# Attention probabilities transposed by a DMA in place of TensorE, in a hybrid attention and convolution layer

**Trace summary.** One profiled execution on the slowest core, in us unless ns is written; L12 is line 12 of the kernel. 1 busy time (PEld: TensorE's weight loads), 2 busy tenths in 40 slices (PEclk: granted clock), 3 DMA queues, 4 the chain that ended last, 5 costly groups with the idle time before them and its releaser, 6 DMA issues.

```text
span 713.4 us, 11521 instructions; the slowest of 8 cores (707.0 to 713.4 us)
## 1 busy us (share of the span) xinstructions
PE 558.3 (78%) x3874; PEld 288.3 (40%) x3874; DVE 502.7 (70%) x746; ACT 283.3 (40%) x647; POOL 60.1 (8%) x96
## 2 busy tenths in 40 slices
PE   0111115399999999999999999999979299999980
PEld 0111112145444467455655555554434044444430
DVE  4000001079999999999998999999994547468773
ACT  1111111144211374428776968996561126012111
POOL 5211113010000000000000000010110000000000
PEclk9999999589999999999999999999998699999995
DMA  8999999979545851356098363389688941174312
GB/s 142 191 188 188 191 186 198 174 221 181 84 67 99 153 87 31 66 109 104 8 156 135 60 115 64 53 130 169 110 105 48 248 144 60 59 236 178 119 59 118
DMA packets 22297, 89.78 MB, mean 126 GB/s; under 512 B 4288, under 2 KB 5472, under 8 KB 15712
## 3 DMA queue, kind: packets, MB, share of 16 engines
q0 software_dynamic: 13840, 76.58, 58.0%
q1 hardware_dynamic: 8400, 12.46, 5.8%
HBM read 139.00 MB, written 8.79 MB: 207 GB/s over the span
## 4 chain that ended last, share of the span: by engine, by line
PE 59%; DMA 23%; issue 8%; DVE 7%; ACT 1%; POOL 1%; DVEq 0%; POOLq 0%; ACTq 0%
PE psf L646 35%; PE psf L828 14%; DMA wb<-wada 14%; DMA woutb<-wout 5%; DVE vT L1055 4%; DMA wres<-wslabs 3%; PE psf L690 2%; PE psf L742 2%; PE psf L763 2%; PE psf L776 1%; PE psf L751 1%; PE psf L657 1%; DVE vT L1164 1%; DVE vT L1102 1%; DVE vT L1169 0%
## 5 line engine op out<-in xcount | busy, mean ns | idle before, releaser
L1055 DVE SCALAR_TENSOR_TENSOR vT<-uT,cpk,vT 128x512 f32<-128x512 f32 (+1 forms) x390 | 317.2, 867 | 5.3 <-ACT vT L892 1.0
L646 PE MATMUL psf<-hT,wb 128*128 128x512 bf16 (+1 forms) x1344 | 262.1, 350 | 0.3 <-DVE gateT L1041 0.3
L646 PEld LDWEIGHTS psf<-hT,wb 128*128 128x128 bf16 x1344 | 115.7, 98 | 129.2 <-issue 0.7
L646 PE MATMUL psf<-chl,wb 128*128 128x2 bf16 x768 | 23.4, 164 | 103.1 <-DMA wb<-wada 103.1
L994 DVE COPY mtmp<-psf 128x2 f32<-128x2 f32 x16 | 2.5, 159 | 115.9 <-PE psf L646 115.9
L845 ACT ACTIVATE hT<-xst,modT,s1T 128x640 bf16<-128x640 f32 (+1 forms) x32 | 26.5, 862 | 115.1 <-DVE s1T L999 77.7
L828 PE MATMUL psf<-woutb,sgcT 128*128 128x512 bf16 x256 | 62.4, 387 | 9.1 <-DMA woutb<-wout 9.1
L646 PEld LDWEIGHTS psf<-chl,wb 128*128 128x128 bf16 x768 | 22.4, 101 | 107.8 <-issue 106.4
L828 PE MATMUL psf<-woutb,yTa 128*128 128x512 bf16 x256 | 62.4, 387 | 4.4 <-DMA woutb<-wout 4.1
L905 ACT ACTIVATE P<-psf,nm 128x161 f32<-128x161 f32 x128 | 48.8, 394 | 9.9 <-DVE nm L1063 9.3
L963 ACT ACTIVATE sq<-vT,nmean 128x2048 bf16<-128x2048 f32 x8 | 16.0, 2000 | 85.4 <-DVE nmean L1152 85.4
(11 more groups left out here) (101 smaller groups left out, 566.3 us busy)
## 6 DMA issues: line engine op xcount, KB each, us to landing
wb<-wada POOLq DMA_DIRECT2D x24, 1024.0 KB, 20.7
wb<-wslabs POOLq DMA_DIRECT2D x19, 1024.0 KB, 8.6
woutb<-wout POOLq DMA_DIRECT2D x16, 512.0 KB, 10.2
vT<-xs SPq DMA_DIRECT2D x8, 1024.0 KB, 11.1
out<-vT POOLq DMA_DIRECT2D x8, 1024.0 KB, 4.3
xst<-xT POOLq DMA_DIRECT2D x8, 640.0 KB, 24.5
xst<-xT POOLq DMA_DIRECT2D x8, 512.0 KB, 29.3
wres<-wslabs POOLq DMA_DIRECT2D x2, 1024.0 KB, 26.2
```

Of the source, the lines that this page charges most:

```text
L646: ins = e.matmul(out, lhsT=l, rhs=r, start=(i == 0), stop=(i == len(pairs) - 1))
L1055: e.scalar_tensor_tensor(out=acc[:, lo:lo + n], in0=ub[:, 2 + j + lo:2 + j + lo + n], scalar=cpk[:, C_CW + r * 31 + j:C_CW + r * 31 + j + ...
```

**Timings so far.**

- time, three runs: 735.34, 714.48, 737.69 us (median 735.34)
- profiled execution: 714.96 us, span of the slowest core 713.4 us
- spans of all cores: 707.0 to 713.4 us, granted clock 0.955 to 0.962
- PE (TensorE) busy: 558.3 us (78%)
- DVE (VectorE) busy: 502.7 us (70%)
- ACT (ScalarE) busy: 283.3 us (40%)
- software DMA queue (weights, x): 76.58 MB, 58.0% of 16 engines
- hardware DMA queue (SyncE): 12.46 MB, 5.8%
- chain that ended last: PE 59%, DMA 23%, issue 8%, DVE 7%

**Reference program.**

```python
h = x * (1.0 + scale) + shift                    # scale, shift, gate = split(silu(c) @ w_ada + b_ada)
q, k, v, g_attn, glu_a, glu_b, g_conv = split(h @ w_in)
# banded attention, 16 query heads, 4 key heads, head_dim 64, window 128, sink logit per head
scores = einsum('bnqhgd,bnkhd->bnhgqk', qb, kw) * (HEAD_DIM ** -0.5) + bias      # masked to the window
probs = softmax(concatenate([scores, sink], -1), -1)[..., :-1]
y_attn = einsum('bnhgqk,bnkhd->bnqhgd', probs, vw) * silu(g_attn)
# convolution branch
u = glu_a * sigmoid(glu_b)                       # then causal depthwise convolution of width 31
y_conv = (silu(layer_norm(conv(u))) @ w_pw + b_pw) * silu(g_conv)
out = layer_norm(ALPHA * x + gate * (concatenate([y_attn, y_conv], -1) @ w_out))
```

**Modification.** The eight TensorE transposes and the ScalarE copy of an iteration are replaced by one DMA transpose, from `Pb` to `PT`, issued on SyncE's queue when E2 is done. Each waits for the one before it to land, and for PV of two iterations earlier. The blocks of `PT` change their order, and PV reads them accordingly. The scheduler gets a new engine row XT with an assumed 4.0 us, and so the fixed order of all engines can change.

```diff
-PE_US = dict(unit=3.46, V=1.78, M=1.02, Gs=0.83, S=1.05, TP=0.46, PV=0.45, LS=0.45, PW=1.73, WO=6.9)
+PE_US = dict(unit=3.46, V=1.78, M=1.02, Gs=0.83, S=1.05, PV=0.45, LS=0.45, PW=1.73, WO=6.9)
...
-TABLE_US, HOP, STEP, MB_US, X_US = 1.28, 0.35, 0.18, 3.1, 1.6
+TABLE_US, HOP, STEP, MB_US, X_US, XT_US = 1.28, 0.35, 0.18, 3.1, 1.6, 4.0
...
-                    "E2": [("RD", i)] + ([("TP", i - 2)] if i >= 2 else []),
-                    "TP": [("E2", i)] + ([("EV", i - 1)] if i else []),
-                    "EV": [("TP", i)] + ([("PV", i - 2)] if i >= 2 else []),
-                    "PV": [("EV", i)] + ([("Y", i - 1)] if i else []) + evacs("V", lambda u: True),
+                    "E2": [("RD", i)] + ([("XT", i - 2)] if i >= 2 else []),
+                    "XT": [("E2", i)] + ([("PV", i - 2)] if i >= 2 else []),
+                    "PV": [("XT", i)] + ([("Y", i - 1)] if i else []) + evacs("V", lambda u: True),
...
-    PT = [sb("PT%d" % i, [128, 2, 512], BF16, o_P + 9280 + i * 2048) for i in range(2)]
+    PT = [sb("PT%d" % i, [128, 8, 128], BF16, o_P + 9280 + i * 2048) for i in range(2)]
...
+            for i in range(32):
+                e.wait_ge(s_Pb, 4 * (i + 1))
+                if i >= 1:
+                    e.wait_ge(d_pt[(i - 1) % 2], 16 * ((i - 1) // 2 + 1))
+                if i >= 2:
+                    e.wait_ge(s_PV, i - 1)
+                e.dma_start_transpose(out=PT[i % 2][:, :, :], in_=A(Pb[i % 2], 0, [[1, 1024]])).then_inc(d_pt[i % 2], 16)
...
-                elif kind == "TP":
-                    i = row[1]
-                    e.wait_ge(s_Pb, 4 * (i + 1))
-                    if i >= 1:
-                        e.wait_ge(s_PT, i)
-                    for hb in range(2):
-                        for s in range(4):
-                            ins = e.transpose(out=psb[:, hb * 512 + s * 128:hb * 512 + (s + 1) * 128],
-                                              in_=Pb[i % 2][:, s, hb * 128:(hb + 1) * 128], identity=identb[:, :])
-                    ins.then_inc(s_TP, 1)
...
-                    e.wait_ge(s_PT, i + 1)
+                    e.wait_ge(d_pt[i % 2], 16 * (i // 2 + 1))
...
-                                           rhs=A(PT[i % 2], hb * 512 + odd * QB, [[128, 4], [2 * QB, 2], [1, QB]]),
+                                           rhs=A(PT[i % 2], hb * 128 + odd * QB, [[256, 4], [2 * QB, 2], [1, QB]]),
...
-                        e.wait_ge(s_TP, i - 1)
+                        e.wait_ge(d_pt[i % 2], 16 * (i // 2))
...
-                elif kind == "EV":
-                    i = row[1]
-                    e.wait_ge(s_TP, i + 1)
-                    if i >= 2:
-                        e.wait_ge(s_PV, i - 1)
-                    e.activation(out=A(PT[i % 2], 0, [[1, 1024]]), in_=psb[:, :], func=AF.Identity).then_inc(s_PT, 1)
```

More of the change, by code:

```diff
@@ L64, in units_of @@
     return [(typ, idx, ci, tg) for ci in range(2) for tg in range(2)]
-PE_US = dict(unit=3.46, V=1.78, M=1.02, Gs=0.83, S=1.05, TP=0.46, PV=0.45, LS=0.45, PW=1.73, WO=6.9)
-ACT_US = dict(unit=0.5, V=0.4, Gs=0.2, c0=1.14, E1=1.5, H=0.72, E2=1.3, EV=0.91, LT=1.03, MU=0.55, SD=0.6,
+PE_US = dict(unit=3.46, V=1.78, M=1.02, Gs=0.83, S=1.05, PV=0.45, LS=0.45, PW=1.73, WO=6.9)
+ACT_US = dict(unit=0.5, V=0.4, Gs=0.2, c0=1.14, E1=1.5, H=0.72, E2=1.3, LT=1.03, MU=0.55, SD=0.6,
               Z=0.75, SQ=2.4)
@@ L80, in stage_order @@
     fin, where = {}, {}
-    order = dict(pe=[], act=[], dve=[], dma=[])
-    clock = dict(pe=0.0, act=0.0, dve=0.0, dma=4 * MB_US + 8 * X_US)
+    order = dict(pe=[], act=[], dve=[], dma=[], sp=[])
+    clock = dict(pe=0.0, act=0.0, dve=0.0, dma=4 * MB_US + 8 * X_US, sp=0.0)
     units = FIRST + SECOND + BURST + THIRD + [u for s_ in SLABS[NRES:] for u in units_of(s_)]
@@ L85, in stage_order @@
     todo = dict(pe=[("pe", u) for u in units], act=[], dve=[])
-    att = [(k, i) for i in range(32) for k in ("S", "TP", "PV")]
     ring = dict(next=0, size=4, last={}, prev={}, bank={})
@@ L150, in needs @@
             return [("c0", row[1], row[3] if row[1] < 2 else 2)]
-        if k in ("S", "MX", "E1", "RD", "E2", "TP", "EV", "PV", "Y"):
+        if k in ("S", "MX", "E1", "RD", "E2", "XT", "PV", "Y"):
             i = row[1]
@@ L227, in us_of @@
             return MB_US if k == "wout" else 2 * MB_US
+        if eng == "sp":
+            return XT_US
         if eng == "act":
@@ L247, in stage_order @@
     heads = dict(
-        pe=[todo["pe"], [("S", i) for i in range(32)], [("TP", i) for i in range(32)], [("PV", i) for i in range(32)],
+        pe=[todo["pe"], [("S", i) for i in range(32)], [("PV", i) for i in range(32)],
             [("LS", n) for n in range(16)], [("PW", n) for n in range(8, 16)], [("WO", n) for n in range(16)]],
         act=[[("act", u) for u in units if u[0] not in ("Ga", "M")], [("H", kc) for kc in range(KC)], c0_rows] +
-            [[(k, i) for i in range(32)] for k in ("E1", "E2", "EV")] +
+            [[(k, i) for i in range(32)] for k in ("E1", "E2")] +
             [[("LT", n) for n in range(16)], [("MU", 0), ("MU", 1)],
@@ L257, in stage_order @@
             [[(k, n) for n in range(8)] for k in ("NMN", "FO")],
+        sp=[[("XT", i) for i in range(32)]],
         dma=[[("slab", si) for si in range(NRES, len(SLABS))], [("wpw", 0), ("wpw", 1)], [("wout", kc) for kc in ahead]])
-    bonus = dict(S=0.4, TP=0.4, PV=0.4, LS=0.4, PW=4.0)
+    bonus = dict(S=0.4, PV=0.4, LS=0.4, PW=4.0)
     while True:
         best = None
-        for eng in ("pe", "act", "dve", "dma"):
+        for eng in ("pe", "act", "dve", "dma", "sp"):
             cands = [q[0] for q in heads[eng] if q]
@@ L273, in stage_order @@
                 tab = table_of(row) if eng == "act" else None
-                key = start - bonus.get(row[0], 0.0) if eng == "pe" else start if eng == "dma" else start + (
+                key = start - bonus.get(row[0], 0.0) if eng == "pe" else start if eng in ("dma", "sp") else start + (
                     0.6 if row[0] == "conv" else -0.5 if row[0] in ("VA", "VB", "VR") else 0.0) + (0.7 if tab not in (None, state["table"]) else 0.0)
-                rank = (key, n) if eng == "dma" else (key, at, n)
+                rank = (key, n) if eng in ("dma", "sp") else (key, at, n)
                 if pick is None or rank < pick[0]:
@@ L444, in build @@
     psf = nc.alloc_psum_tensor("psf", [128, 4096], F32)
-    psb = psf[:, 7 * 512:8 * 512].bitcast(BF16)
     order, fin, ring = stage_order()
@@ L496, in build @@
         d_xt = [sem("d_xt%d" % i) for i in range(4)]
+        d_pt = [sem("d_pt%d" % i) for i in range(2)]
         d_out = [sem("d_out%d" % i) for i in range(4)]
-        s_eb, s_ebv, s_mods, s_unit, s_S, s_TP, s_PV, s_ln, s_pw, s_wo = (
-            sem(n) for n in ("s_eb", "s_ebv", "s_mods", "s_unit", "s_S", "s_TP", "s_PV", "s_ln", "s_pw", "s_wo"))
+        s_eb, s_ebv, s_mods, s_unit, s_S, s_PV, s_ln, s_pw, s_wo = (
+            sem(n) for n in ("s_eb", "s_ebv", "s_mods", "s_unit", "s_S", "s_PV", "s_ln", "s_pw", "s_wo"))
         s_va, s_vb2, s_vr, s_ts = (sem(n) for n in ("s_va", "s_vb2", "s_vr", "s_ts"))
-        s_ct, s_h, s_aev, s_c0, s_P32, s_Pb, s_PT, s_vb, s_mu, s_sd, s_z, s_sq, s_sd4 = (
-            sem(n) for n in ("s_ct", "s_h", "s_aev", "s_c0", "s_P32", "s_Pb", "s_PT", "s_vb", "s_mu",
+        s_ct, s_h, s_aev, s_c0, s_P32, s_Pb, s_vb, s_mu, s_sd, s_z, s_sq, s_sd4 = (
+            sem(n) for n in ("s_ct", "s_h", "s_aev", "s_c0", "s_P32", "s_Pb", "s_vb", "s_mu",
                              "s_sd", "s_z", "s_sq", "s_sd4"))
@@ L678, in _ @@
                     first_products(j - 1)
+            seen = {0}
             e.wait_ge(d_id, 16)
-            seen = {0}
             for row in order["pe"]:
@@ L789, in _ @@
                         e.wait_ge(s_y, 32)
-                        e.wait_ge(s_PT, 32)
                     for k, (buf, bk) in enumerate(zip((vbb, vsq), sum_bank[tg])):
```

**After the run.** New time over old: 1.088, so slower.

| | before | after |
|---|---|---|
| median of 10 runs | 715.27 us | 779.37 us (770.55 to 782.46) |
| ratio to before | | 1.088, 95% interval 1.084 to 1.092 |
| profiled execution, span | 714.96, 713.4 us | 782.46, 780.9 us |
| last matmul of the input projections begins | 529.0 us | 596.6 us |
| PE busy, DVE busy | 558.3, 502.7 us | 560.5, 503.4 us |

Some executions of any of these kernels run a few per cent longer, with the cores of one die at a lower granted clock, as those of 735 to 738 us of the kernel before; the ratios, and single times where only one is given, leave them out.

What follows compares the result with a forecast made beforehand. TensorE and VectorE together were taken to bind the kernel between 250 and 484 us. From 714.5 us, a 12 us gain less 5 us for stalls gave 707.5 us, predicted as 708 us, range 694 to 768 us.

Steps and rivals of the forecast that it cites:

- TensorE bound the kernel there: Between 250 and 484 us: TensorE and VectorE bind together, TensorE busy 49.67 and later 49.60 of 50 us.
- the copies' 32.4 us of ScalarE: ScalarE copies, 1.012 us each and 32.4 us in all, are removed but lie off the binding path.
- The size of the gain: Whole kernel: 12 us gained by removing the TensorE transposes, before 5 us is added for stalls.
- The 19.5 us for the transposes: TensorE in attention: eight transposes per iteration hold it 0.61 us, 19.5 us for 32 iterations.
- some 5 us through in attention: Attention: VectorE keeps its work, had 2 to 6% idle, and gives back perhaps 5 of the 19.5 us.
- the rest at the end: Output projection: remaining gain can come here, as its weight loads start earlier if the last input projection ends earlier.
- wait 37.52 us for its weights: Output projection: waits 37.52 us for weights whose load starts after the last input projection.
- 5 us for stalls behind the transposes: TensorE at products with V: 5 us added for stalls where its fixed order comes too early.
- The price of a transpose: Each 256 KB DMA transpose: estimated 4 to 7 us beside loads, judged from slab landings; no row prices one.
- The busy share of the DMA engines, 66 to 77%: Loads beside the transposes hold the DMA engines 66% to 77%; used in estimating each transpose's time.
- a transpose up to 6 us fits: Iterations start 7.4 us apart, so a transpose of up to about 6 us fits, with some TensorE stalls.
- a serial chain at 9 us for each transpose: Slower side: 9 us transposes space iterations, 50 us more, about 765 us; chance of over 2% slower 0.37.

**Why the prediction was wrong.**

**Main cause.** The DMA transposes share the DMA engines with the weight loads, and when the two meet, the transpose lands late: 3.1 us as a rule without a load in flight, up to 22.9 us beside several. All 13 transposes of over 6 us had a load in flight beside them, and one of the 19 others. TensorE runs in a fixed order and stood 60.9 us, in nine waits, at products whose probabilities had not landed. With the loads made small, and everything else left alone, the longest landing was 4.9 us, TensorE waited for no transpose, and the kernel took 703.84 us instead of 779.37. The same small loads in the kernel before changed nothing (715.47 us).

**What the prediction had right.** TensorE bound the kernel there, and the copies' 32.4 us of ScalarE were off the path. The size of the gain came, too: 12 us was the forecast for a kernel freed of the transposes, and with small loads the ratio to before was 0.985, some 11 us. But that was in part luck, as it did not come from where it was said to. The 19.5 us for the transposes counts the eight of an iteration to their last end, 0.61 us, though the next matmuls start before that (start, us, engine, line, of the kernel before):

```profile
334.70 0.61 PE L763 MATMUL psf<-identb,Pb 128*128 128x128 bf16 x8
335.15 0.60 PE L776 MATMUL psf<-PT,Vz 128*128 128x256 bf16 x4
```

From start to start it is 0.45 us, about 14 us for 32 iterations. Of this the forecast let some 5 us through in attention, since VectorE had little idle time, and looked for the rest at the end, where the output projection waits for weights. With small loads the last matmul of the input projections begins at 517.8 instead of 529.0 us, 11.2 us earlier, and what follows takes 184.7 us against 184.4: all of the gain lies before that point, and none at the end. VectorE did not hold it back, as some of its work moved behind that point: it is busy 125.3 us from 520 us to the end, against 113.7 us from 529 us on before. The forecast also had the output projection wait 37.52 us for its weights. That was the time of the loads; TensorE stood 13.2 us for them. That wait is gone both in the changed kernel and with small loads, but one of 21.0 and 21.5 us for the convolution branch's activations stands in its stead.

**The step that failed.** The prediction added 5 us for stalls behind the transposes. This term measured some 75 us: 703.84 us with small loads, 779.37 us without, with 60.9 us of waits on TensorE. The price of a transpose was right as an average, 4 to 7 us forecast and 6.5 us in the mean, but the average hid two values: 3.1 us, the quiet one, in most, and 6 to 23 us in 13 of the 32. The busy share of the DMA engines, 66 to 77%, was read as an even load. In fact the loads come in bursts of one to four, most of them released by TensorE as it finishes a slab, and the engines are full for 5 to 30 us at a stretch: busy 0.97 of the time from 392 to 417 us, and 0.22 from 417 to 436 us. The Trainium skill, DMA: Bandwidth & Descriptors, section Rules for kernel authors, says that DMAs started by different engines run on the same 16 DMA engines and interleave. The trace agrees: SyncE's transposes waited beside GpSimd's loads, 22.9 us at worst, though no queue was shared.

**The chain has little slack.** The forecast was that a transpose up to 6 us fits, as iterations stand 7.4 us apart. With landings up to 5.6 us TensorE waited for none, so that much is not refuted, though no run tried an even 6 us. But 7.4 us is a mean as well: in the kernel before the copies into `PT` mostly start 2 to 8 us after each other, and three gaps of 23 to 32 us raise the mean. There are two buffers and one transpose in flight, so a late one also stops ScalarE (35.8 us, waiting to write the probabilities two iterations on), and with it the softmax. Planning the products with V 8 us later in the fixed order helped little: 771.6 us, with 55.1 us of waits on TensorE. That order also ended attention 43 us after the last matmul of the input projections, so it is no clean measure of placement alone.

**The clock adds to it.** After a wait, TensorE runs slower for a while: 16 matmuls of 512 columns took 5.49 us after a wait of 6.13 us, where they take 3.62, and the granted clock from 330 to 336 us was 0.64, so partly at the lower of its two levels. The mean granted clock between 249 and 566 us was 0.88; before it was 1.00 in the stage. Busy time up to the last input projection rose by 7.9 us (285.7 against 277.8), although some 14 us of transposes had gone, so about 22 us, an estimate, are slower work. Idle time rose from 1.2 to 62.3 us. Together, 7.9 and 61.1 us are 69 us, the loss in the span within 2 us (the stretches begin a microsecond apart).

**What was not the main cause.** The new fixed order and the added traffic: with 24 transposes still issued, in that order, but read by nobody, the ratio to before was 1.002 (0.996 to 1.009), and the five cores that waited for no DMA spanned 697.3 to 698.7 us. The traffic does slow the weight loads, from 8.6 to 10.6 us in the changed kernel, where TensorE waited 0.8 us for them; in the kernel with 24 of them one slab came so late on two cores that TensorE waited 5.4 and 4.1 us.

**The side that was named.** The prediction's way to a slower kernel was a serial chain at 9 us for each transpose, 765 us. The direction was this one, but not the form: the mean was 6.5 us and the median 3.2 us, and the late ones alone did it. Its 765 us is also too low, and the range ended at 768 us.

**What stays open.** Why a transpose beside loads takes as long as it does. With an eighth of the data the longest landing was 13.2 us instead of 22.9, and the kernel took 749.18 us, so neither "as many turns as packets" nor "all loads first" alone describes it. Loads cut into parts with gaps, or held back until a transpose has landed, were not tried.

**What to carry to other kernels.**

A DMA in a chain that repeats every few microseconds has to be priced by its landing beside the bulk loads of that stretch, not by its quiet time or the mean busy share: look at when loads are issued and in what bursts. If an engine that binds waits for it in a fixed order, each meeting is a stall, and the slower clock after it is paid on top. Work taken off a bound engine gains only if what replaces it stays within the slack of the buffers around it, in the worst case and not in the median.

**What was unexpected of the hardware.**

- A DMA transpose of 128 x 1024 bf16 (256 KB) within SBUF lands in 3.1 us in quiet, and holds SyncE's queue for 1.22 us; one of 128 x 128 lands in 2.2 us. The other seven blocks, 229,376 bytes, take 0.8 to 0.9 us, which makes 255 to 287 GB/s, an estimate. The Trainium skill, DMA: Bandwidth & Descriptors, section Latency and other measured facts, has 261 GB/s as the effective rate of a DMA transpose with a non-contiguous middle dimension. That lies within what these runs give.
- Its 8.4 MB in all came as some 33,800 packets more on the hardware queue (42,192 against 8,400), about 1,056 for each transpose, against 13,840 for the 76.58 MB of the software queue.
- A transpose whose result nobody read took up to 34.2 us beside five bulk loads.
- The delay goes both ways: beside such transposes a 1,024 KB weight slab took 27.2 us to land, where the median before was 8.6 us.
